# Dummy products in TensorE's gaps at the head of a transformer block, and the first norm's two rows spread ahead of the first modulation chunk

## The chip, the cores and the metric

One Trainium2 chip; the kernel runs on all 8 cores at once, each of which computes the same first stages for all 512 tokens and the output of 64 tokens of its own. No core waits for another. The metric is the device time of one execution in microseconds: that of its slowest core. All shapes are fixed, and all data are float32.

## The reference

The block has three parts (a feed-forward network, a token mixer, a second feed-forward network), each with a modulation computed from a vector c ahead of it and a layer norm behind it. What the change touches is the beginning: the first norm of x, and the first two modulation vectors, from which the first network's input h is made.

```python
x = layer_norm(x, ln_in_g, ln_in_b)
c_act = jax.nn.silu(c)
for l in range(DEPTH):
    ada = (c_act @ w_ada[l] + b_ada[l]).reshape(c.shape[0], 3, 3, D_MODEL)
    mod = lambda i, j: ada[:, i, j][:, None, :]
    h = x * (1.0 + mod(0, 1)) + mod(0, 0)
    x = layer_norm(ALPHA * x + 0.5 * mod(0, 2) * swiglu(h, ffn1_w_in[l], ffn1_w_out[l]), ln1_g[l], ln1_b[l])
    ...
```

Here x is 512 x 1024, w_ada is 1024 x 9216, and ffn1_w_in is 1024 x 5632. The change adds no term to this and leaves none out.

## The kernel before

The activations lie with the 1024 features on the partitions, in 8 tiles of 128 x 512 (tile m holds features 128 m to 128 m + 127 of all tokens). Each engine has a program of its own, written out by hand in the order of issue; the engines wait for one another by semaphores alone, and each does its instructions strictly in the order of its program. So the place of a call in the TensorE program, which is what the change edits, is the order of the work.

The TensorE program begins with `WARM` = 10 dummy products of a tile of ones with itself, 128 x 128 (L902), into a bank of PSUM whose content nobody reads. A float32 product appears in the trace as two matmul instructions, so these ten are 20.

`first_norm` (L711) then sums x and its squares over the features, by products with a column of ones: for each tile m one product for x (L716) and one for its squares (L718). It waits for the four DMAs of x, two tiles each, and for the squares, which ScalarE (even tiles, L1323) and VectorE (odd tiles, L1722) make. The four products of two tiles write to different 32 partitions of bank 0 and run side by side. VectorE copies the sums to SBUF (`sqsum`, L1724), and `first_norm_columns` (L722, products L726) turns them into columns: the mean and the mean square of each token.

VectorE makes the norm's factors from the columns in small operations of 128 x 4 (L1521 to L1530), with a square root on ScalarE in the middle (L1191). `st[:, 0]`, the mean, is ready with the first of them, and `st[:, 5]`, the reciprocal deviation, with the last. `first_norm_row(i)` (L730, products L733) spreads either of them over all partitions, as a row of 512 tokens: row 0 into bank 2, row 1 into bank 3.

`first_modulation_rows(k)` (L690, products L699) multiplies silu(c) by chunk k of w_ada (`ada_first[k]`, 1 MB, one DMA each), for the 128 features of tile k. ScalarE copies the result (`arow`, L1181), and `first_modulation_cols(k)` (L703, products L707) turns it into two columns. VectorE makes shift and scale from them (`first_columns`, L1729 to L1733).

VectorE's `first_tile(0)` (L1741) takes the mean's row off tile 0 (L1746), then does `first_columns(0)`, then waits for the second row and makes h of tile 0 in two halves (L1755). ScalarE rounds each half to its high part (L1210), and VectorE makes the low part (L1759). With these, and with the first weight panel split into a high and a low part (ScalarE L1170, then GpSimd L626), the products of the first FFN start (L660 to L662). ScalarE's copy of chunk 0 (L1181) stands ahead of its split of panel 0 in its program.

The order of TensorE around the change: `first_norm`, `first_norm_columns`, `first_modulation_rows(0)`, `first_norm_row(0)`, `first_modulation_cols(0)`, `first_norm_row(1)`, `first_modulation_rows(1)`, `WARM_AGAIN` = 2 dummy products (L912), `first_ffn`. SyncE issues all DMAs: x, the identity, then chunks and panels in the order of `FIRST_LOADS`.

Of the kernel before, what the change touches and what calls it, by code (L numbers as in the profile page):

```python
# [28 lines left out]
P = 128  # L29
# [49 lines left out]
FIRST_SPLITS = [[1], [], [2], [3], [], [4], [5], [6]]  # L79
AHEAD = 2  # L80
WARM, WARM_AGAIN = 10, 2
WARM_SUMS = 2

# [164 lines left out]
def build(nc, xT, cols, ada_w, ada1, ffn1_in, ffn1_out, kv_w, w1, w2, pos, ident_in,  # L249
          core_in, dist_in, ln_rows_in, mix_w, gate_w, pool_w, branch_a, branch_b, mixout_w, ffn2_in, ffn2_out, out):  # L250
    with ExitStack() as ctx:
        def at(name, shape, offset, dt=F32):
            return nc.alloc_sbuf_tensor_at(name, shape, dt, offset=offset)
# [73 lines left out]
        ones = at("ones", [P, P], o + 512)  # L327
# [30 lines left out]
        psum = ctx.enter_context(nc.psum_tensor("psum", [P, 8, T], F32))  # L358
# [297 lines left out]
        def _(pe):  # L656
# [33 lines left out]
            def first_modulation_rows(k):  # L690
                b = 6 + k % 2
                pe.wait_ge(ada0_landed[k], 16)
                if k == 0:
                    pe.wait_ge(cpad_made, 1)
                if k >= 2:
                    pe.wait_ge(first_mod, k - 1)
                for r in range(KT):
                    q = r % 4
                    ins = pe.matmul(psum[32 * q:32 * q + 32, b, 0:2 * P], cpad[:, r, :],  # L699
                                    ada_first[k][:, r, :], start=(r < 4), stop=(r >= 4))  # L700
                ins.then_inc(first_rows, 1)

            def first_modulation_cols(k):  # L703
                b = 6 + k % 2
                pe.wait_ge(first_rows_taken, k + 1)
                for i in range(2):
                    ins = pe.matmul(psum[:, b, 2 * P + 2 * i:2 * P + 2 * i + 2], arow[:, k, P * i:P * i + P],  # L707
                                    ones[:, 0:2], start=True, stop=True)
                ins.then_inc(first_cols, 1)

            def first_norm():  # L711
                for m in range(KT):
                    if m % 2 == 0:
                        pe.wait_ge(x_landed[m // 2], 16)
                    q = 32 * (m % 2)
                    pe.matmul(psum[q:q + 32, 0, :], ones[:, 0:32], X[:, m, :], start=(m < 2), stop=(m >= 6))  # L716
                    pe.wait_ge(x_squared if m % 2 else sq_done, m // 2 + 1)
                    ins = pe.matmul(psum[64 + q:96 + q, 0, :], ones[:, 0:32], hbuf[:, m, :],  # L718
                                    start=(m < 2), stop=(m >= 6))
                ins.then_inc(x_summed, 1)  # L720

            def first_norm_columns():  # L722
                pe.wait_ge(pick_made, 5)
                pe.wait_ge(x_sums_taken, 1)
                for t in range(TT):
                    ins = pe.matmul(psum[:, 1, 2 * t:2 * t + 2], sqsum[:, t * P:(t + 1) * P], pick[:, :],  # L726
                                    start=True, stop=True)
                ins.then_inc(x_stats, 1)

            def first_norm_row(i):  # L730
                pe.wait_ge(stats_small, i + 1)
                for t in range(TT):
                    ins = pe.matmul(psum[:, 2 + i, t * P:(t + 1) * P], st[:, (0, 5)[i], t:t + 1].broadcast_to([P, P]),  # L733
                                    ident[:, :], start=True, stop=True)
                ins.then_inc(rows_ready, 1)
# [162 lines left out]
                            k += 1  # L898

            pe.wait_ge(memset_done, 1)  # L900
            for i in range(WARM):
                pe.matmul(psum[:, 7, 0:P], ones[:, :], ones[:, :], start=True, stop=True)  # L902
            first_norm()
            first_norm_columns()
            first_modulation_rows(0)
            pe.wait_ge(ident_landed, 16)
            first_norm_row(0)
            first_modulation_cols(0)
            first_norm_row(1)
            first_modulation_rows(1)  # L910
            for i in range(WARM_AGAIN):
                pe.matmul(psum[:, 1, 0:P], ones[:, :], ones[:, :], start=True, stop=True)  # L912
            first_ffn()
            keys(0)
            own_inputs()
# [90 lines left out]
            for g in range(GROUPS):  # L1006
                for kt in range(HID_T):
                    ins = pe.matmul(psum[0:N_CMP, 0, 320 + 64 * g:384 + 64 * g],
                                    hidden[:, 2 * kt + 1, 32 * g:32 * g + N_CMP], w2s[:, 1, kt, :],
                                    start=(kt == 0), stop=(kt == 1))  # L1010
# [4 lines left out]
            for i in range(N_PAIRS):  # L1015
# [3 lines left out]
                                start=True, stop=True)  # L1019
# [18 lines left out]
            for s in range(4, NU + 2):  # L1038
# [8 lines left out]
                if s == 4:  # L1047
# [3 lines left out]
                    for g in range(4):  # L1051
                        ins = pe.matmul(psum[:, 1, OWN * g:OWN * (g + 1)], w[:, g * P:(g + 1) * P], means[:, g, :],
                                        start=True, stop=True)
# [37 lines left out]
            def keep_clock(n, b):  # L1091

                for _ in range(n):
                    pe.matmul(bank(b, P), ones[:, :], ident[:, :], start=True, stop=True)

            def own_totals(n, b):

                pe.wait_ge(fold_made, 1)
                pe.wait_ge(own_squared, n)
                pe.matmul(psum[:, b, 0:2], fold_rows[:, :], own_st[:, 0:2], start=True, stop=True).then_inc(ln_totals, 1)  # L1100

            def spread(r, b):

                for p in (0, OWN):
                    ins = pe.matmul(psum[p:p + OWN, b, :], ones[p:p + 1, 0:OWN], ln_src[p:p + 1, r, :], start=True, stop=True)
                ins.then_inc(rows_turned, 1)
# [6 lines left out]
            spread(0, 4)  # L1114
            keep_clock(WARM_SUMS, 2)
            own_totals(1, 0)
# [988 lines left out]
```

## Time and profile before

| what | us |
|---|---|
| median of 3 runs without a profile | 592.8 |
| lowest and highest of them | 592.55, 599.6 |
| the profiled execution, slowest core | 595.15 |
| span of its slowest core (core 4), first to last instruction | 593.4 |
| spans of all 8 cores | 587.7 to 593.4 |

In a timeline row "x8" are eight instructions that follow one another, and the time beside the start is that from the first one's start to the last one's end.

### The profile page before, as it was taken

Reading aid. Unit: us, or ns where it says so; the run is one execution under the profiler, and the core shown is the slowest. Engines: PE = TensorE matmul, PEld = TensorE weight load, DVE = VectorE, ACT = ScalarE, POOL = GpSimd, SP = SyncE. Lnnn points to the kernel's source line nnn. Section 1 sums busy time; section 2 is a strip of 40 time slices with the busy share of each in tenths; the row PEclk is TensorE's granted clock in tenths of the full one; section 3 lists DMA queues with packets and bytes.
Section 4 is the critical chain, followed back from the end, with each engine's and each line's share of the span. In section 5 each row is a group of like instructions: output and inputs, shape, how many; then the busy total and the mean of one; then the engine's idle time right before and its main releaser. Section 6 shows DMA issues by size and latency. Waiting matters only on the chain.

```text
span 593.4 us, 7897 instructions; the slowest of 8 cores (587.7 to 593.4 us)
## 1 busy us (share of the span) xinstructions
PE 570.8 (96%) x3147; PEld 414.0 (70%) x3147; DVE 290.7 (49%) x487; ACT 184.0 (31%) x280; POOL 203.8 (34%) x104
## 2 busy tenths in 40 slices
PE   6999999999999999999999999999999999999963
PEld 3677887887887887887887887898597554333311
DVE  3454489787466566566454472258531622311002
ACT  3444833323223323324222221238421433300010
POOL 0332455474454454453644454346351000000000
PEclk9799999999999999999999999999999999899998
DMA  8992666766566466456556982738998999999992
GB/s 222 345 328 90 200 184 218 257 215 223 162 209 213 147 208 213 159 193 204 191 192 221 292 287 79 240 107 247 295 279 271 307 335 335 308 342 330 312 344 79
DMA packets 49769, 139.18 MB, mean 235 GB/s; under 512 B 5314, under 2 KB 10306, under 8 KB 48450
## 3 DMA queue, kind: packets, MB, share of 16 engines
q1 hardware_dynamic: 49588, 138.60, 72.9%
q8 instruction: 25, 0.41, 0.3%
q10 hardware_dynamic: 144, 0.08, 0.1%
q14 instruction: 12, 0.10, 0.1%
HBM read 138.39 MB, written 0.26 MB: 234 GB/s over the span
## 4 chain that ended last, share of the span: by engine, by line
PE 86%; DMA 8%; DVE 2%; ACT 2%; issue 1%; SPq 0%; POOL 0%; DVEq 0%
PE psum L660 21%; PE psum L661 21%; PE psum L662 21%; PE psum L770 10%; DMA ring<-in_ffn_out 6%; DMA ada_first<-in_ada 2%; PE psum L699 2%; PE psum L935 1%; PE psum L810 1%; PE psum L803 1%; PE psum L678 1%; PE psum L733 1%; PE psum L825 1%; PE psum L829 1%; PE psum L824 1%; PE psum L986 1%
## 5 line engine op out<-in xcount | busy, mean ns | idle before, releaser
L626 POOL TENSOR_TENSOR w_lo<-raw,w_hi 128x1024 fp32r<-128x1024 f32 x74 | 187.1, 2529 | 230.6 <-ACT w_hi L1170 230.5
L660 PE MATMUL psum<-h_hi,w_hi 128*128 128x512 f32 x352 | 138.6, 394 | 0.0
L661 PE MATMUL psum<-h_lo,w_hi 128*128 128x512 f32 x352 | 137.1, 390 | 0.0
L662 PE MATMUL psum<-h_hi,w_lo 128*128 128x512 f32 x352 | 137.1, 389 | 0.0
L1646 DVE SCALAR_TENSOR_TENSOR acc<-ada_raw,cact,acc 128x512 f32<-128x512 f32 x98 | 109.9, 1155 | 40.6 <-DMA ada_raw<-in_ada_w 40.3
L1170 ACT ACTIVATE w_hi<-raw 128x1024 fp32r<-128x1024 f32 x74 | 78.0, 1054 | 93.2 <-PE psum L662 71.4
L660 PEld LDWEIGHTS psum<-h_hi,w_hi 128*128 128x128 f32 x352 | 66.1, 188 | 17.6 <-issue 4.1
L662 PEld LDWEIGHTS psum<-h_hi,w_lo 128*128 128x128 f32 x352 | 66.1, 188 | 14.0
L661 PEld LDWEIGHTS psum<-h_lo,w_hi 128*128 128x128 f32 x352 | 66.1, 188 | 13.2
L660 PE MATMUL psum<-act_hi,w_hi 128*128 128x512 f32 (+1 forms) x198 | 73.0, 368 | 0.0
L662 PE MATMUL psum<-act_hi,w_lo 128*128 128x512 f32 (+1 forms) x198 | 72.4, 366 | 0.0
L661 PE MATMUL psum<-act_lo,w_hi 128*128 128x512 f32 (+1 forms) x198 | 72.4, 365 | 0.0
L660 PEld LDWEIGHTS psum<-act_hi,w_hi 128*128 128x128 f32 x198 | 37.3, 189 | 7.2 <-issue 1.2
L1234 ACT ACTIVATE act_hi<-scr 128x512 fp32r<-128x512 f32 x21 | 13.3, 633 | 91.4 <-DVE scr L1668 91.4
L662 PEld LDWEIGHTS psum<-act_hi,w_lo 128*128 128x128 f32 x198 | 37.3, 189 | 6.1
L661 PEld LDWEIGHTS psum<-act_lo,w_hi 128*128 128x128 f32 x198 | 37.4, 189 | 5.8
L770 PE MATMUL psum<-ring,h 128*64 128x512 f32 (+1 forms) x96 | 40.7, 579 | 0.5 <-DMA ring<-in_ffn_out 0.4
L771 PE MATMUL psum<-ring,h 128*64 128x512 f32 (+1 forms) x96 | 40.7, 579 | 0.0
L1663 DVE SCALAR_TENSOR_TENSOR scr<-scr,psum 128x512 f32<-128x512 f32 x22 | 15.0, 683 | 44.4 <-ACT scr L1240 44.4
L770 PEld LDWEIGHTS psum<-ring,h 128*64 128x64 f32 x96 | 13.1, 141 | 25.7 <-issue 24.3
L770 PE MATMUL psum<-ring,actT 128*64 128x512 f32 x44 | 20.7, 600 | 6.4 <-DMA ring<-in_ffn_out 6.4
L1240 ACT ACTIVATE scr<-psum 128x512 f32<-128x512 f32 x22 | 13.0, 593 | 42.0 <-PE psum L662 42.0
(304 smaller groups left out, 695.8 us busy)
## 6 DMA issues: line engine op xcount, KB each, us to landing
ada_raw<-in_ada_w SPq DMA_DIRECT2D x112, 256.0 KB, 4.7
raw<-in_ffn_in SPq DMA_DIRECT2D x44, 512.0 KB, 4.2
ring<-in_ffn_in SPq DMA_DIRECT2D x32, 512.0 KB, 13.8
ring<-in_mix_w SPq DMA_DIRECT2D x24, 512.0 KB, 7.5
ring<-in_ffn_out SPq DMA_DIRECT2D x22, 512.0 KB, 16.5
ada_first<-in_ada SPq DMA_DIRECT2D x8, 1024.0 KB, 14.5
raw<-in_ffn_out SPq DMA_DIRECT2D x16, 448.0 KB, 3.9
ring<-in_ffn_in SPq DMA_DIRECT2D x16, 384.0 KB, 15.5
```

Of the source, the lines that this page charges most:

```text
L626: gp.tensor_tensor(w_lo[:, p % 4, :], raw[:, p % 2, :], w_hi[:, p % 4, :].bitcast(F32), ALU.subtract).then_inc(split_done, 1)
L660: pe.matmul(o_, w_hi[:, wslot, ws], xh, start=first, stop=False)
L661: pe.matmul(o_, w_hi[:, wslot, ws], xl, start=False, stop=False)
L662: return pe.matmul(o_, w_lo[:, wslot, ws], xh, start=False, stop=last)
L699: ins = pe.matmul(psum[32 * q:32 * q + 32, b, 0:2 * P], cpad[:, r, :], ada_first[k][:, r, :], start=(r < 4), stop=(r >= 4))
L770: pe.matmul(psum[0:OWN, b, 0:half], tokens, w[:, col:col + half], start=first, stop=last)
L771: return pe.matmul(psum[OWN:2 * OWN, b, 0:half], tokens, w[:, col + half:col + width], start=first, stop=last)
L1170: act.activation(w_hi[:, p % 4, :], raw[:, p % 2, :], ACT.Copy).then_inc(split_hi, 1)
L1234: act.activation(act_hi[:, c - 1, :], scr[:, (c - 1) % 2, :], ACT.Copy).then_inc(act_hi_done, 1)
L1240: act.activation(scr[:, c % 2, :], bank(b), ACT.Tanh, scale=0.5).then_inc(tanh_done, 1)
L1646: dve.scalar_tensor_tensor(a, ada_raw[:, b, :], sc, a, ALU.mult, ALU.add).then_inc(ada_used, 1)
L1663: dve.scalar_tensor_tensor(scr[:, c % 2, :], scr[:, c % 2, :], 1.0, bank(b), ALU.add, ALU.mult).then_inc(gated, 1)
```

## The change

A helper `warm(n, b)` issues n dummy products into bank b. In `first_norm` five of them are issued behind tile 1's products and one behind tile 3's (`WARM_X`); five more (`WARM_STATS`) follow the last product of the sums, ahead of `first_norm_columns`. The first norm's row 0 is spread ahead of the first modulation chunk's products, and row 1 ahead of its columns: `first_norm_row(0)`, `first_modulation_rows(0)`, `first_norm_row(1)`, `first_modulation_cols(0)`. The two existing groups of dummies keep their number and place. No other engine's program changes.

```diff
+WARM_X, WARM_STATS = {1: 5, 3: 1}, 5
...
+            def warm(n, b):
+                for i in range(n):
+                    pe.matmul(psum[:, b, 0:P], ones[:, :], ones[:, :], start=True, stop=True)
+
             def first_norm():
                 for m in range(KT):
...
                     ins = pe.matmul(psum[64 + q:96 + q, 0, :], ones[:, 0:32], hbuf[:, m, :],
                                     start=(m < 2), stop=(m >= 6))
+                    if m in WARM_X:
+                        warm(WARM_X[m], 7)
                 ins.then_inc(x_summed, 1)
+                warm(WARM_STATS, 7)
...
             pe.wait_ge(memset_done, 1)
-            for i in range(WARM):
-                pe.matmul(psum[:, 7, 0:P], ones[:, :], ones[:, :], start=True, stop=True)
+            warm(WARM, 7)
             first_norm()
             first_norm_columns()
-            first_modulation_rows(0)
             pe.wait_ge(ident_landed, 16)
             first_norm_row(0)
+            first_modulation_rows(0)
+            first_norm_row(1)
             first_modulation_cols(0)
-            first_norm_row(1)
             first_modulation_rows(1)
-            for i in range(WARM_AGAIN):
-                pe.matmul(psum[:, 1, 0:P], ones[:, :], ones[:, :], start=True, stop=True)
+            warm(WARM_AGAIN, 1)
             first_ffn()
```

## Rows read from the trace of the kernel before

**Rows 1.** The page's part 4, the chain that ended last, by engine.

```profile
PE 86%; DMA 8%; DVE 2%; ACT 2%; issue 1%; SPq 0%; POOL 0%; DVEq 0%
```

**Rows 2.** Timeline of core 4: start, duration (us), engine, line, operation, [idle before it].

```profile
14.80 1.02 PE L726 MATMUL psum<-pick,sqsum 128*128 128x2 f32 x8 [0.88 <-DVE sqsum L1724]
15.87 0.16 DVE L1521 COPY st<-psum 128x4 f32<-128x4 f32 x1 [1.21 <-PE psum L726]
...
16.61 1.15 PE L699 MATMUL psum<-ada_first,cpad 128*32 128x256 f32 x16 [0.78 <-DMA ada_first<-in_ada]
...
17.68 2.08 PE L733 MATMUL psum<-ident,st 128*128 128x128 f32 x8
...
24.66 0.48 PE L660 MATMUL psum<-h_hi,w_hi 128*128 128x512 f32 x1
```

**Rows 3.** Timeline of core 0, the same columns.

```profile
9.62 1.06 PE L718 MATMUL psum<-hbuf,ones 128*32 128x512 f32 x1 [1.32 <-ACT hbuf L1323]
...
10.48 1.06 PE L718 MATMUL psum<-hbuf,ones 128*32 128x512 f32 x1
...
16.94 1.02 PE L726 MATMUL psum<-pick,sqsum 128*128 128x2 f32 x8 [0.90 <-DVE sqsum L1724]
...
17.89 1.07 PE L699 MATMUL psum<-ada_first,cpad 128*32 128x256 f32 x16
...
18.89 1.16 PE L733 MATMUL psum<-ident,st 128*128 128x128 f32 x8
...
19.62 0.16 DVE L1530 SCALAR_TENSOR_TENSOR st<-psum,st 128x4 f32<-128x4 f32 x1
...
19.89 0.51 PE L707 MATMUL psum<-ones,arow 128*128 128x2 f32 x4
...
20.25 1.14 PE L733 MATMUL psum<-ident,st 128*128 128x128 f32 x8
...
20.69 0.21 DVE L1729 SCALAR_TENSOR_TENSOR mod<-psum,first_b,colv 128x1 f32<-128x1 f32 x1
...
21.07 0.21 DVE L1733 SCALAR_TENSOR_TENSOR mod<-psum,colv,mod 128x1 f32<-128x1 f32 x1
...
21.43 0.88 DVE L1755 SCALAR_TENSOR_TENSOR psum<-X,mod,psum 128x256 f32<-128x256 f32 x2
...
23.45 0.50 PE L660 MATMUL psum<-h_hi,w_hi 128*128 128x512 f32 x1 [0.42 <-DVE h_lo L1759]
```

**Rows 4.** L743 on core 0, then on core 4: duration ns min/median/max, first and last start.

```profile
L743 PE MATMUL psum<-ident,scr x8: 272/272/273, 394.2 to 405.2; 128*128 128x128 f32 x8
...
L743 PE MATMUL psum<-ident,scr x8: 272/273/273, 394.9 to 405.9; 128*128 128x128 f32 x8
```

**Rows 5.** Spans of single cores, with the mean granted clock.

```profile
core 0: 591.3 us, clock 0.986
...
core 3: 591.3 us, clock 0.990
core 4: 593.4 us, clock 0.986
```

**Rows 6.** Stretches of core 4: busy us by engine, granted clock, DMA share, GB/s.

```profile
16.00:18.00 2.00, 1.39 (x17) 0.73 (x18) 1.22 (x8) 0.36 (x2) 0.00 (x0) 0.87 1.03 365
18.00:20.00 2.00, 2.00 (x11) 2.00 (x11) 0.20 (x1) 1.13 (x2) 0.79 (x1) 0.50 1.00 334
```

**Rows 7.** Stretches of core 0, the same columns.

```profile
8.00:10.00 2.00, 0.68 (x5) 0.20 (x8) 1.89 (x8) 1.99 (x3) 0.00 (x0) 0.61 0.92 259
...
14.00:16.00 2.00, 2.00 (x14) 0.27 (x6) 0.00 (x0) 0.00 (x0) 0.00 (x0) 0.69 1.01 344
```

**Rows 8.** Timeline of core 3.

```profile
11.86 1.06 PE L718 MATMUL psum<-hbuf,ones 128*32 128x512 f32 x1
...
16.30 1.02 PE L726 MATMUL psum<-pick,sqsum 128*128 128x2 f32 x8 [0.88 <-DVE sqsum L1724]
...
22.82 0.50 PE L660 MATMUL psum<-h_hi,w_hi 128*128 128x512 f32 x1
```

## The prediction

> **What bounds the kernel now.** I read four views, in this order: the chain of work that ended last, the spans of the cores, then the head of single cores instruction by instruction, and the granted clock in short stretches of it.
>
> The chain says which engine to follow: TensorE carries 86% of it and DMA 8% [rows 1]. The change touches only the first 25 us, so the question is how much later or earlier the long run of products in the first FFN begins, and whether that difference reaches the end. It does: from the first product (L660) to the first transposes of the second norm (L743) core 0 takes 394.2 - 23.45 = 370.75 us and core 4 takes 394.9 - 24.66 = 370.24 us [rows 2, 3, 4]. A core that starts its products 1.2 us later is still 0.7 us behind 370 us on. I carry every shift of the first product to the end of its core one to one.
>
> The kernel's time is that of its slowest core. Core 4 ends last at 593.4 us; cores 0 and 3 stand 2.1 us below it at 591.3 [rows 5]; none of the other five is later than these two. The run took 595.15 us, 1.75 us more than that span, and the median of the runs without a profile, 592.8 us, is 2.35 us below it. Without core 4's lead the slowest span would be 591.3, and 591.3 + 1.75 = 593.05 is close to the median.
>
> Why core 4 is last stands in its head [rows 2, 6]. Its eight products of the norm columns (L726) start at 14.80, the first modulation chunk's products (L699) wait 0.78 us for their DMA until 16.61, and in the stretch 16 to 18 us the granted clock falls (0.87 on average, 0.50 from 18 us on: 1.2 GHz in place of 2.4). The four products that spread the norm's first row (L733) then take 2.08 us; on core 0 at full clock 1.16 us [rows 3]. From L726 to the first FFN product core 4 takes 24.66 - 14.80 = 9.86 us, core 0 takes 23.45 - 16.94 = 6.51 us.
>
> Core 0 has its half clock earlier: 0.61 on average over 8 to 10 us, so from about 8.4 us, and 0.69 over 14 to 16 us, so full again at about 15.2 us [rows 7]. That is while it sums x and its squares: its passes of four products lie 0.86 us apart and take 1.06 us each [rows 3]. Core 3 is also at half there: 1.06 us at 11.86 [rows 8]. So each core has its slow stretch at its own place.
>
> **The change, part by part.** I count from t, the start of L726 on a core, and call the first FFN product f.
>
> *The new order.* Before, on core 0 [rows 3], TensorE runs without a gap: L726, L699 from 17.89, L733 from 18.89, the columns L707 from 19.89, the second L733 from 20.25. The columns' results go to VectorE (L1729 to L1733, 20.69 to 21.28) while TensorE is still spreading the second row, so they are hidden. VectorE starts h at 21.43 (L1755), which is t + 4.49, and f follows 2.02 us later.
>
> After, the columns come behind both rows, and VectorE's three small operations have nothing to hide behind. The sum: from L726 to the end of the copy of the mean 15.87 + 0.16 - 14.80 = 1.23 us [rows 2], 0.05 for the hand-over (the second L733 ends at 21.39 and L1755 starts at 21.43), row one 1.00 (18.89 to 19.89), L699 1.00 (17.89 to 18.89), row two 1.00, L707 0.51 to its end, 0.05, VectorE's columns 0.59, 0.05: 5.48. The second row's own input is ready at 19.62 + 0.16 = t + 2.84, and row two starts only at t + 3.28, so that is not waited for. h starts at t + 5.48 in place of t + 4.49, and f is t + 7.50 in place of t + 6.51: **0.99 us later** at full clock. Bounds: nothing, if L1755 were held by something else anyway, and 0.36 + 0.59 + 0.51 = 1.46, the whole of issue, columns and tail. Behind f hangs the same on all cores. ScalarE's copy of chunk 0 and its split of the first panel come later too, since L699 comes later by 1.3 us; on core 0 that copy is over well ahead of f before, and I cost it at nothing, its cover being that same VectorE path; if the cover were gone it would be a few tenths.
>
> What the order gives back is the wait for a late chunk 0: on core 4 L699 waits until 16.61, t + 1.81; after, it is not due before t + 2.28, and row one fills the wait.
>
> *Dummies behind the sums (five).* A 128x128 product costs 1.00 / 4 = 0.25 us at full clock [rows 3] and 2.08 / 4 = 0.52 at half [rows 2]; by core 0's passes (1.06 against about half) I take 0.47 at half. Five cost 1.25 us. They run while VectorE copies the sums, a gap of 0.88 us on core 4 and 0.90 on core 0 (the idle time in L726's row) [rows 2, 3]. So L726 starts 1.25 - 0.88 = 0.37 us later. Behind them on TensorE is L726 and all that follows; VectorE waits for it. Bounds: 0 to 0.5.
>
> By the Trainium skill (TensorE: Matmul & The Clock Gate, Back-to-back issue gap) 128 columns take 56 ns at full clock; five such would cost an estimated 0.28 us and be hidden wholly. The row of 1.00 us for four float32 products contradicts this price, and the sum goes by the row.
>
> *Dummies behind tiles 1 and 3 (five and one).* On core 4, at full clock, tiles arrive slower than the products need them; 1.25 + 0.25 us fill waits, I take 0, bounds 0 to 0.3. On core 0 the clock falls at 8.4 us, before the first product on squares at 9.62, so before any of these dummies can be issued: the fall stays. Its passes run back to back, so dummies push them: 5 x 0.47 = 2.35 us, less the half of it (1.18) that the pushed products get back because they now run after 15.2 us at full clock, plus 0.25: 1.42 us, and 1.25 - 0.90 = 0.35 behind the sums: t moves by about **1.7 us**. Bounds 0.35 (clock back early) and 2.95 (nothing got back). For core 3, also at half while it sums, I take 1.2, between 0.37 and 1.7, nearer to core 0.
>
> *The clock of the statistics' stage.* On core 4 the dummies and row one fill the two gaps of 0.88 and 0.78 us after which its clock fell, so I take full clock there: t' = 14.80 + 0.37 = 15.17, f = 15.17 + 7.50 = 22.67, 2.0 us earlier than 24.66.
>
> **Sum.** Core 4: 593.4 - 2.0 = 591.4. Core 0: 591.3 + 1.7 + 1.0 = 594.0. Core 3: 591.3 + 1.2 + 1.0 = 593.5. The slowest goes from core 4's 593.4 to core 0's 594.0: +0.6 against this execution (595.75 with what lies around the span). In a run in which no core stands out as core 4 does, it goes from 591.3 to 594.0: +2.7. Since the profiled execution shows all eight cores, I weigh it two thirds: 0.4 + 0.9 = **+1.3 us**, 592.8 + 1.3 = **594.1 us**. Both ends give a range of its own of 593.0 to 595.8. A measurement of this kernel can tell about 2%, 12 us, from no change: this is no change by that.
>
> **Rivals.** *Faster: full clock on every core through the whole head.* For it: the dummies lie just where TensorE waits, and core 4 fell after such waits. Against: core 0 fell before any could run [rows 3, 7]. Then core 3 moves by 0.37 + 0.99 = 1.36 to 592.65. Core 0's stream of 15.2 - 9.62 = 5.6 us at half would shrink by 2.8, and with six dummies (1.5), 0.35 and 0.99 added it stays at 591.3; core 4 ends at 591.4. The slowest goes from 593.4 to 592.65: 592.8 - 0.75 = **592.05 us**. A rule of the Trainium skill stands behind it (TensorE: Matmul & The Clock Gate, Part 1): the throttled state is the default and activity releases it. The trace agrees on core 4, whose idle stretches came ahead of the fall, and no run yet shows what dummies do.
>
> *Slower by more: the clock falls ahead of the first FFN product.* After the new order TensorE has done L699 of chunk 1 and the two last dummies at about t + 4.7 + 1.0 + 0.5 = t + 6.2 and waits until t + 7.5: a gap of 1.3 us where core 0 had 0.42 (L660's row) [rows 3]. For it: core 4 fell after 0.88 and 0.78. Against: the stage ahead of it is denser now. Core 0's half clock held from 8.4 to 15.2 us, 6.8 us [rows 7]; with products back to back that loses up to 3.4 us, a shorter fall 1. I take 2.2: 594.1 + 2.2 = **596.3 us**. It decides where such a fall meets a core near the last.
>
> *The change doesn't do what it says: core 4's clock falls all the same.* Then it ends at 593.4 + 0.37 + 0.99 = 594.8, +1.4: **594.2 us**, the forecast's time by another way.
>
> **How the numbers follow.** Forecast 0.5, faster 0.2, slower by more 0.17, fall stays 0.13. The range takes the faster case in and a core 4 that moves by its full 2.0 in part (591.0), and on the other side most of the fall ahead of the first product (597.0). Nothing here is worth 12 us: faster by over 2% 0.01, within 2% 0.98, slower by over 2% 0.01.
>
> **What would show it.** Right: on a core at full clock L1729 runs after the second L733 and alone, and f - t is near 7.5 us; L726 starts behind a dummy, not behind VectorE's copy; on a core with half clock during the sums, t is later than 17.5 us; on none is the clock at half between L726 and L699. Wrong: f - t of 6.5 or less at full clock (the order costs nothing), all cores at full clock from 9 us on (the faster rival), or a granted clock of 0.50 in the first FFN products (the slower one).

## The result and the profile after

The change made the kernel slower: 596.83 us against 593.25 on the same chip, median of 22 runs each, a ratio of 1.0055 with an interval of 1.0043 to 1.0067. That is about +3.3 us where +1.3 was predicted; by the 2% bound it is no change. 596.83 lies just inside the forecast's whole range, which ends at 597.0, and outside the 593.0 to 595.8 that its sum gave. Three of the 22 runs after, 653.9 to 668.1 us at a lower granted clock on one die, are left out of the ratio. The profiled execution took 598.77 us.

Below, t is the start of the norm columns' products and f the first FFN product, as in the prediction. In the kernel after, the line numbers are a few higher: L734 are the columns' products (L726 before), L741 the rows (L733), L700 the first chunk's products (L699), L708 its columns (L707), L714 the dummies, L661 the first FFN product (L660).

The spans of the cores, which answer to [rows 5]:

```profile
core 0: 591.0 us, clock 0.988
core 1: 592.0 us, clock 0.986
core 2: 596.9 us, clock 0.985
core 3: 590.8 us, clock 0.989
core 4: 593.2 us, clock 0.987
core 5: 588.9 us, clock 0.990
core 6: 591.4 us, clock 0.986
core 7: 595.2 us, clock 0.990
```

Core 4, which was last before, is third now. Core 2 is last, and core 0, which the forecast had last at 594.0, ended at 591.0. The timeline of core 4, which answers to [rows 2]:

```profile
11.11 2.50 PE L714 MATMUL psum<-ones 128*128 128x128 f32 x10
...
17.61 1.38 PE L714 MATMUL psum<-ones 128*128 128x128 f32 x10
17.75 0.69 DVE L1730 COPY sqsum<-psum 128x512 f32<-128x512 f32 x1 [5.52 <-PE psum L723]
...
18.83 0.95 PE L734 MATMUL psum<-pick,sqsum 128*128 128x2 f32 x8
19.82 0.16 DVE L1527 COPY st<-psum 128x4 f32<-128x4 f32 x1 [1.38 <-PE psum L734]
...
20.13 1.13 PE L741 MATMUL psum<-ident,st 128*128 128x128 f32 x8 [0.35 <-DVE st L1527]
...
21.19 1.07 PE L700 MATMUL psum<-ada_first,cpad 128*32 128x256 f32 x16
...
22.19 1.16 PE L741 MATMUL psum<-ident,st 128*128 128x128 f32 x8
...
23.18 0.51 PE L708 MATMUL psum<-ones,arow 128*128 128x2 f32 x4
...
23.73 0.22 DVE L1735 SCALAR_TENSOR_TENSOR mod<-psum,first_b,colv 128x1 f32<-128x1 f32 x1 [1.53 <-PE psum L708]
...
24.46 0.88 DVE L1761 SCALAR_TENSOR_TENSOR psum<-X,mod,psum 128x256 f32<-128x256 f32 x2
...
26.48 0.50 PE L661 MATMUL psum<-h_hi,w_hi 128*128 128x512 f32 x1 [1.15 <-DVE h_lo L1765]
```

Read it from t: L734 at 18.83, and f at 26.48, 7.65 us later. It is 7.65 us on every one of the eight cores, where before it was 6.51 to 9.86. The columns' small operations (L1735) now run alone, behind both rows, and TensorE waits 1.15 us ahead of its first product. But t itself, 14.80 before, is 18.83: the five dummies (ten instructions) behind tile 1 took 2.50 us. The clock of core 4 says why, in the view of [rows 6]:

```profile
8.00:10.00 2.00, 0.74 (x3) 0.19 (x6) 1.59 (x5) 1.71 (x3) 0.00 (x0) 0.60 0.91 285
10.00:12.00 2.00, 2.00 (x10) 0.89 (x5) 1.15 (x2) 1.09 (x2) 0.00 (x0) 0.50 1.07 411
...
14.00:16.00 2.00, 2.00 (x14) 0.45 (x10) 0.00 (x0) 0.00 (x0) 0.00 (x0) 0.70 1.08 342
16.00:18.00 2.00, 2.00 (x19) 0.65 (x12) 0.25 (x1) 0.00 (x0) 0.00 (x0) 1.00 0.92 295
```

It falls to 0.50 in a stretch in which TensorE was busy 0.74 of 2 us, stays there while x is summed, and is at 1.00 from 16 us on. This core had its fall behind t before; now it has it ahead of t, on top of the dummies. Core 0, the prediction's example for half clock there, had the full clock at that place this time, and its five dummies took 1.38 us:

```profile
10.56 1.38 PE L714 MATMUL psum<-ones 128*128 128x128 f32 x10
...
16.36 0.95 PE L734 MATMUL psum<-pick,sqsum 128*128 128x2 f32 x8
...
24.01 0.50 PE L661 MATMUL psum<-h_hi,w_hi 128*128 128x512 f32 x1 [1.15 <-DVE h_lo L1765]
```

So there are two kinds of cores: t is 16.4 on cores 0 and 5, and 18.5 to 18.8 on cores 2, 3, 4, 6 and 7 (17.8 on core 1). The mean of t went from 15.88 to 17.96, that of f from 23.25 to 25.61.

Does it reach the end? At the second norm's transposes (L751 here, answering to [rows 4]), on core 4 and then on core 2:

```profile
L751 PE MATMUL psum<-ident,scr x8: 272/273/332, 397.2 to 408.6; 128*128 128x128 f32 x8
...
L751 PE MATMUL psum<-ident,scr x8: 272/272/273, 398.3 to 409.3; 128*128 128x128 f32 x8
```

From f to there core 4 took 397.2 - 26.48 = 370.7 us, 0.5 more than before. The others took 370.2 to 370.7, except core 2 with 398.3 - 26.41 = 371.9: at 104 us its TensorE waited 1.50 us for VectorE's sum of a later modulation chunk. Behind that the ends no longer follow f: cores 2 and 3 began 0.24 us apart and ended 6.1 us apart.

### The profile page after: what moved, and what is told of

Read it like the earlier page. It is cut to its first block, busy times and chain, and to the rows that moved or that the text cites. A ratio compares the mean times of both kernels' runs of the same rounds, so it can differ in the third digit from the quotient of the medians.

```text
span 596.9 us, 7941 instructions; the slowest of 8 cores (588.9 to 596.9 us)
## 1 busy us (share of the span) xinstructions
PE 573.9 (96%) x3169; PEld 415.9 (70%) x3169; DVE 284.9 (48%) x487; ACT 183.7 (31%) x280; POOL 202.5 (34%) x104
## 4 chain that ended last, share of the span: by engine, by line
PE 82%; DMA 8%; DVE 5%; ACT 3%; issue 2%; POOL 1%; DVEq 0%; SPq 0%; ACTq 0%
PE psum L661 19%; PE psum L663 18%; PE psum L662 18%; PE psum L778 13%; DMA ada_raw<-in_ada_w 4%; DMA ring<-in_ffn_out 3%; PE psum L818 1%; DVE acc L1652 1%; PE psum L941 1%; DMA colv<-in_cols 1%; PE psum L700 1%; PE psum L811 1%; PE psum L714 1%; PE psum L679 1%; PE psum L833 1%
## 5 line engine op out<-in xcount | busy, mean ns | idle before, releaser
L661 PE MATMUL psum<-h_hi,w_hi 128*128 128x512 f32 x352 | 138.6, 394 | 1.2 <-DVE h_lo L1765 1.2
L661 PEld LDWEIGHTS psum<-h_hi,w_hi 128*128 128x128 f32 x352 | 66.0, 188 | 19.0 <-issue 4.1
L661 PE MATMUL psum<-act_hi,w_hi 128*128 128x512 f32 (+1 forms) x198 | 73.0, 369 | 0.0
L661 PEld LDWEIGHTS psum<-act_hi,w_hi 128*128 128x128 f32 x198 | 37.3, 189 | 7.2 <-issue 1.2
L778 PE MATMUL psum<-ring,h 128*64 128x512 f32 (+1 forms) x96 | 41.4, 588 | 0.0
L779 PE MATMUL psum<-ring,h 128*64 128x512 f32 (+1 forms) x96 | 41.4, 588 | 0.0
L778 PE MATMUL psum<-ring,actT 128*64 128x512 f32 x44 | 20.6, 600 | 6.3 <-DMA ring<-in_ffn_out 6.3
```

Of the source, the lines that this page charges most:

```text
L661: pe.matmul(o_, w_hi[:, wslot, ws], xh, start=first, stop=False)
L778: pe.matmul(psum[0:OWN, b, 0:half], tokens, w[:, col:col + half], start=first, stop=last)
L779: return pe.matmul(psum[OWN:2 * OWN, b, 0:half], tokens, w[:, col + half:col + width], start=first, stop=last)
```

## The experiments

Five runs undo or keep parts of the change, three hold the clock in another way, three look at what a shift is worth at the end, and one repeats the change. They ran on three chips; each ratio is to the kernel before on the same chip. t and f are means over the eight cores of one profile each, that is of one execution. The kernel before, profiled again, is the line that the others stand against.

| kernel | t | f | f - t, lowest and highest | ratio to before |
|---|---|---|---|---|
| before again (e8) | 15.81 | 23.30 | 6.51 to 9.29 | 1.0004 (0.9993 to 1.0016) |
| the change | 17.96 | 25.61 | 7.65 to 7.66 | 1.0055 (1.0043 to 1.0067) |
| the change again (e9) | 18.05 | 25.70 | 7.65 to 7.66 | 1.0044 (1.0023 to 1.0064) |
| new order alone (e1) | 15.47 | 23.98 | 7.72 to 9.33 | 1.0050 (1.0037 to 1.0064) |
| new order alone, again (e10) | 15.53 | 24.26 | 7.72 to 9.34 | 1.0029 (1.0012 to 1.0046) |
| six dummies behind tiles alone (e2) | 17.60 | 25.28 | 6.52 to 9.31 | 1.0041 (1.0027 to 1.0054) |
| five behind the sums alone (e3) | 16.21 | 22.81 | 6.45 to 7.07 | 1.0006 (0.9990 to 1.0021) |
| order and five behind the sums (e5) | 16.04 | 23.70 | 7.65 to 7.66 | 1.0010 (1.0000 to 1.0019) |
| early dummies, old order (e4) | 15.30 | 22.23 | 6.51 to 7.49 | 1.0001 (0.9992 to 1.0010) |
| e4, order, five behind the sums (e7) | 15.62 | 23.39 | 7.64 to 8.66 | 1.0006 (0.9995 to 1.0018) |
| e4 with a delay ahead of f (e6) | 15.31 | 24.83 | 8.39 to 11.68 | 1.0025 (1.0013 to 1.0036) |
| the change and early dummies (e11) | 16.27 | 23.92 | 7.65 to 7.66 | 1.0019 (1.0003 to 1.0034) |
| e4 with half of each of its last four loads (e12) | 15.28 | 22.83 | 6.64 to 9.84 | 1.0065 (1.0041 to 1.0088) |

**The new order alone.** Against the changed kernel:

```diff
-WARM_X, WARM_STATS = {1: 5, 3: 1}, 5
+WARM_X, WARM_STATS = {}, 0
```

> All dummies of the change are left out; only the new order of the two rows, the first chunk's products and its columns stays. Theory A (the order costs about 1.1 us on its own, the dummies behind tiles 1 and 3 the rest): on cores at full clock from L734 (the norm columns) to the first FFN product 7.6 us, where the kernel before has 6.5; t (the norm columns' start) as before, 14 to 17 us; time 0.6 to 1.1 us above the kernel before, ratio 1.001 to 1.002. Rival B (the dummies cost all of it): the same time as the kernel before within 0.3 us, and 6.5 us from the columns to the first product.

It cost more than expected, so I ran it again:

> The new order alone, without dummies, once more: its first five runs gave 1.005 with the first product at 24.0 us on average, more than kernels with a later one. A (the time follows the head; the clock's fall behind the norm's columns varies from run to run and was frequent there): 1.0015 to 1.003. B (the order without dummies costs more than its head shows): 1.004 or more again.

The second ratio lies at the upper end of the first theory's range. Its timeline, core 0, shows what the order does without dummies:

```profile
14.89 1.02 PE L734 MATMUL psum<-pick,sqsum 128*128 128x2 f32 x8 [0.88 <-DVE sqsum L1730]
16.27 1.97 PE L741 MATMUL psum<-ident,st 128*128 128x128 f32 x8 [0.35 <-DVE st L1527]
18.16 1.83 PE L700 MATMUL psum<-ada_first,cpad 128*32 128x256 f32 x16
...
24.22 0.50 PE L661 MATMUL psum<-h_hi,w_hi 128*128 128x512 f32 x1 [1.15 <-DVE h_lo L1765]
```

TensorE has waited 0.88 us ahead of L734 and 0.35 ahead of L741, and then L741 and L700 take 1.97 and 1.83 us in place of 1.13 and 1.07: f - t is 9.33. On five of the eight cores it is 9.3 here, on four in the first run of it; the other cores have 7.72. So the order costs 7.72 - 6.51 = 1.2 us at full clock, and does not by itself keep the clock up. Why the first run, with five executions, was 3 us slower with an f only 0.7 us later stays open.

**The dummies alone, in the old order.** First those behind tiles 1 and 3, then those behind the sums. In both the calls of the rows and the chunk stand as in the kernel before; the diffs leave that part out:

```diff
-WARM_X, WARM_STATS = {1: 5, 3: 1}, 5
+WARM_X, WARM_STATS = {1: 5, 3: 1}, 0
...
```

> Only the dummies behind tiles 1 and 3 of the sums (five and one) are added, in the old order. Theory A: wherever the clock is at half while x is summed the five dummies take 2.1 to 2.5 us and t is later by 1.5 to 2 us, to 17.5 to 18.5; on cores at full clock there t moves by 0.5 at most. From t to the first product 6.5 us at full clock. Time 1.5 to 2.5 us above the kernel before, ratio 1.0025 to 1.004. Rival B (the order costs all of it): within 0.5 us of the kernel before. Rival C (these dummies bring the clock back early and pay for themselves): t no later than 17 on any core.

```diff
-WARM_X, WARM_STATS = {1: 5, 3: 1}, 5
+WARM_X, WARM_STATS = {}, 5
...
```

> Only the five dummies behind the sums are added, in the old order. Theory A: the norm columns start 0.25 to 0.4 us later on every core, and no core has half clock between them and the first FFN product, so that stretch is 6.5 us on every core whose first chunk has landed (8 to 10 us on three cores of the kernel before). The slowest core is then set by the sums: time from 0.7 us below to 0.4 above the kernel before, ratio 0.999 to 1.0007. Rival (five dummies don't hold the clock there): some core still shows 8 us or more, time 0.3 above.

The six dummies give nearly all of the change's loss alone: t moves by 1.8 us and the time by 0.0041 x 595 = 2.4 us. The clock still falls behind t on some cores (f - t to 9.31). The five behind the sums do the opposite: f - t is at most 7.07, the granted clock of no core falls between t and f, f comes 0.5 us earlier, and the time does not change.

**The change without the six.**

```diff
-WARM_X, WARM_STATS = {1: 5, 3: 1}, 5
+WARM_X, WARM_STATS = {}, 5
```

> The change without the six dummies behind tiles 1 and 3: new order and the five dummies behind the sums. A (the terms of the prediction add, each carried to the end): full clock from the norm's columns on every core, first FFN product 7.6 to 7.7 us behind their start, that start at 14.6 to 17.8 us as with the five dummies alone, mean of the first product near 23.9 us; ratio 1.0025 (1.0015 to 1.0035), so that the rest up to the whole change's 1.0055 is the six dummies'. B (the order costs more than its place in the head, whatever the clock does): ratio 1.0045 or more, although no clock falls. C (the six dummies cost nothing, their delay lies beside other work): ratio 1.0055 as for the whole change.

Nearest the first theory, but below its range: 0.6 us, for an f that is 0.4 us later. f - t is 7.65 everywhere, as in the whole change. The six dummies are what lies between this and the whole change: 1.0044 to 1.0055 less 1.0010, or 2.0 to 2.7 us, for 25.6 - 23.70 = 1.9 us of f.

**Dummies ahead of the fall.** Where the clock falls early it does so while TensorE waits for the squares of tile 0, ahead of the place of any dummy of the change. Here three dummies stand in that wait and three more ahead of x ("early dummies" below); the others of the change are left out, and the order is the old one:

```diff
-WARM, WARM_AGAIN = 10, 2
-WARM_X, WARM_STATS = {1: 5, 3: 1}, 5
+WARM, WARM_AGAIN = 13, 2
+WARM_X, WARM_STATS = {}, 0
...
                     pe.matmul(psum[q:q + 32, 0, :], ones[:, 0:32], X[:, m, :], start=(m < 2), stop=(m >= 6))
+                    if m == 0:
+                        warm(3, 7)
...
```

> None of the change's dummies; thirteen in place of ten at the start and three new ones between tile 0's product with x and the wait for its squares, in the old order. Theory A (the clock falls at about 8 to 9 us because TensorE waits for x and for the squares ahead of any dummy of the change): with dummies in that wait the clock is at full from about 9 us on on nearly all cores, the sums end when x has landed, t is 14 to 16.5 us, time 0.5 to 1.5 us below the kernel before, ratio 0.9975 to 0.999. Rival (dummies there don't hold the clock either, or come at half clock and delay the squares' products): the same time or up to 1 us more.

The head came out as expected and the time did not. Core 0:

```profile
7.39 0.94 PE L714 MATMUL psum<-ones 128*128 128x128 f32 x6
8.77 0.62 PE L725 MATMUL psum<-hbuf,ones 128*32 128x512 f32 x1 [0.44 <-ACT hbuf L1331]
```

The three in the wait take 0.94 us of its 1.4, and the passes behind them take 0.62 us and less where they took 1.06 [rows 3]. All eight cores kept the full clock to f, and f came 1.07 us earlier than in before again. That is one execution: e12 below has the same head, there the clock fell behind t on cores 2 and 4, and f came only 0.47 us earlier. What the six early dummies do hold is the clock of the sums: in none of the five profiles with them does a pass over the squares take over 0.85 us, where in the two profiles of before such passes stand on five and seven of the eight cores. The time stayed where it was; the section below takes that up.

**The same with the change on top.** First with the order and the five behind the sums, then with the whole change:

> Three dummies in the first tile's gap, five behind the sums, and the new order; none behind tiles 1 and 3. A: full clock on every core through the whole head, 7.6 to 7.7 us from the norm's columns to the first product, first product at 23.3 us on average against 22.2 with the old order; ratio 1.002 (1.001 to 1.003), the order's own cost with the clock held. If order and delay are one thing, its ratio lies on the line between the early dummies (1.0001) and the same with the fixed delay, at the place of its first product. B (the order costs more than its place in the head): 1.004 or more.

> The whole change, and three dummies in the first tile's gap, so that the clock should not fall while x is summed. A (the six dummies behind tiles 1 and 3 are dear because they run at half clock, at 0.49 us each, and hold back the passes behind them): five of them take 1.38 us in place of 2.5, about 0.7 us of them lies in the wait for the next tiles of x, so the norm's columns start at 16.2 to 16.8 us on average in place of 18.0 and the first product at 23.9 to 24.5; ratio 1.0015 (1.0005 to 1.003), with three dummies more than the change. B (they cost their place in the program whatever the clock): first product at 25.3 us or later, ratio 1.0035 or more.

The mean f of both came out by the first theory (23.39 and 23.92), the ratio of e7 a little below its range. But e7 did not have the full clock on every core: on core 3 it fell at about 8 us, ahead of the three dummies, which started at 9.60 and took 1.65 us, and core 7 had a fall just ahead of f that the part on the rivals comes back to. In e11 the five dummies behind tile 1 take 1.38 us on every core, as here on core 4:

```profile
10.80 1.38 PE L714 MATMUL psum<-ones 128*128 128x128 f32 x10
...
16.60 0.95 PE L736 MATMUL psum<-pick,sqsum 128*128 128x2 f32 x8
...
24.25 0.50 PE L661 MATMUL psum<-h_hi,w_hi 128*128 128x512 f32 x1 [1.15 <-DVE h_lo L1767]
```

From e7 to e11 the same six dummies cost 0.53 us of f (0.65 without e7's fall on core 7), where from e5 to the change they cost 1.9. Six dummies more make the change's head shorter by 1.8 us and its ratio smaller, 1.0019 beside 1.0044 on one chip, though the two intervals overlap. That the six delay the head as far as they do because they run at half clock is shown by these f; that the time follows is likely by the ratios.

**What a shift is worth at the end.** Against e4:

```diff
-WARM, WARM_AGAIN = 13, 2
+WARM, WARM_AGAIN = 13, 12
```

> The kernel with three dummies in the first tile's gap and the old order, and ten more dummies just ahead of the first FFN product, a delay of the same size on every core: 10 x 0.24 = 2.4 us less a gap of up to 0.4, so the first product at 24.0 to 24.4 us on average in place of 22.2. A (a shift of the first product is carried one to one to the end): against the kernel before, 1.0001 + 2.0 / 595 = 1.0035 (1.0025 to 1.0045). B (a shift shared by all cores is taken up later, where the loads of the last stage are the bound): 1.001 or less.

The first theory's number, at its lower edge, though f came at 24.83 and not at 24.0 to 24.4. The early dummies did not hold the clock everywhere this time: on cores 0, 3 and 4 it fell behind t, on core 3 f - t is 11.68. Against e4 itself this f is 2.6 us later and the ratio 0.0024 higher, 1.4 us.

> The whole change, on the chip of the other experiments. First product at 25.6 us on average, 7.65 us behind the norm's columns on every core, and the clock at half while most cores sum x. A (the time follows the mean place of the first product, and what is later than in the kernel before is carried): 25.6 - 23.3 = 2.3 us, ratio 1.004 (1.003 to 1.0055). B (the change costs something that its head does not show): 1.006 or more.

The change has its loss on another chip too. By f, 25.70 - 23.30 = 2.4 us, and by the ratio 2.6: the head accounts for it.

> The kernel before itself, for its profile beside the others on one chip. Ratio 1.000 (0.9988 to 1.0012). First product at 23.25 us on average as in the profile of before, with the clock at half on some cores between the norm's columns and the first product. A (the last stage is shared within pairs of neighbouring cores): in a pair the core whose first product comes earlier by over 0.3 us ends earlier. B (the difference within a pair comes from elsewhere): no such order.

Pairs of neighbouring cores (0 and 1, 2 and 3, ...) behave as the first theory says here. The profiles of the two kernels and e1 to e11 hold 52 pairs; in 45 of them the two f lie over 0.3 us apart, and in 44 of these the later core also ends later. What the pair does to the time shows in e4, in stretches of its last stage (busy us of PE, PEld, DVE, ACT, POOL; then granted clock, DMA share, GB/s), cores 0 and 1:

```profile
core 0: us, PE busy (x) PEld busy (x) DVE busy (x) ACT busy (x) POOL busy (x), PEclk, DMA share, GB/s
...
520.00:540.00 20.00, 20.00 (x92) 6.36 (x90) 3.61 (x6) 2.18 (x5) 0.00 (x0) 0.99 1.01 338
...
575.00:580.00 5.00, 3.30 (x16) 0.77 (x12) 0.00 (x0) 0.03 (x1) 0.00 (x0) 1.00 0.99 379
580.00:585.00 5.00, 3.86 (x18) 1.11 (x18) 0.00 (x0) 0.00 (x0) 0.00 (x0) 1.00 0.28 116
...
core 1: us, PE busy (x) PEld busy (x) DVE busy (x) ACT busy (x) POOL busy (x), PEclk, DMA share, GB/s
...
520.00:540.00 20.00, 20.00 (x94) 6.41 (x92) 1.80 (x3) 1.68 (x3) 0.00 (x0) 1.00 1.01 336
...
575.00:580.00 5.00, 3.92 (x20) 0.96 (x16) 0.00 (x0) 0.00 (x0) 0.00 (x0) 1.00 0.17 62
580.00:585.00 5.00, 0.59 (x4) 0.30 (x2) 3.15 (x11) 0.93 (x3) 0.00 (x0) 0.82 0.00 0
```

Both cores' DMA is busy all the time, at 336 to 338 GB/s each, and core 1 is done with its loads some 5 us ahead of core 0, though its f was only 0.39 us ahead. Core 0 moves 379 GB/s once core 1 has stopped. Core 1 ends at 588.2 and core 0 at 594.2. By the Trainium skill (HBM Reference, Specifications (TRN2)) the two cores of a pair share about 716 GB/s; the 674 that these rows add up to lie near it. Over the runs of that chip the mean of all eight spans was 590.96 with e4 and 591.67 before, but the two cores of a pair lay 4.18 us apart in place of 2.58 (means of 11 and 20 runs), and the slowest core came out at 593.95 and 594.01. So the cores ended 0.7 us earlier on average, about what an f that is 0.47 to 1.07 us earlier (e12 and e4) would give, and the slowest core ended no earlier.

I tried to show the cause by taking load off the last stage. This kernel is e4 without half of the weights of the last four loads:

```diff
+                if i >= N_RING - 4:
+                    sp.dma_start(ring[ring_slot(i)][0:P // 2, 0:width], src[0:P // 2, :]).then_inc(
+                        ring_landed[landed_sem(i)], 16)
+                    return
```

> The kernel with three dummies in the first tile's gap (ratio 1.0001, though its first product comes 1.1 us earlier), with the last four loads of weights cut to their upper 64 of 128 rows: 1.05 MB less on each core, 2.1 MB on a pair of neighbouring cores, and as much left out of the last products' weights (the lower halves are what the buffers held before). In the last 130 us a pair moves about 670 GB/s together and the later of its cores still waits 6.0 us in all for these loads. A (the later core of a pair ends when the pair's loads are done): 2.1 MB / 670 GB/s = 3.1 us off the slowest core, ratio 0.995 (0.994 to 0.9965). B (the slowest core's end is set by its own products, the loads only accompany them): 0.999 or more.

Neither theory's number: 1.0065 (1.0041 to 1.0088). Half the rows did not land sooner. Core 3, the four loads and two of the waits for them:

```profile
DMA to landing us min/median/max: 17.9/19.3/20.6
```

```profile
577.00 0.64 PE L784 MATMUL psum<-ring,actT 128*64 128x512 f32 x1 [1.64 <-DMA ring<-in_ffn_out]
...
581.03 1.09 PE L784 MATMUL psum<-ring,actT 128*64 128x512 f32 x1 [2.09 <-DMA ring<-in_ffn_out]
```

They took 17.9 to 20.6 us, where the last four whole loads of the same core in e4 took 17.8 to 18.8, and behind a wait of 2.09 us the first product took 1.09 us in place of 0.64, at a granted clock of 0.66 over 580 to 585 us. The Trainium skill (SBUF — State Buffer, Door 1: The DMA port swizzle) says that partitions 0 to 63 reach only half of the ports; the landing times agree, and I should have cut columns. So this kernel tells nothing of the two theories, and that the shared loads cause the pairs' difference stays argued, from the rows and the order of the ends, and not shown.

No version was faster than the kernel before: e3, e4 and e7 stand level with it, and below the change.

## Why the prediction was right and where it missed

**The order: right, 0.15 us short.** f - t was forecast as 7.50 at full clock and is 7.65, 1.14 above the 6.51 of before where the forecast had 0.99. (Between kernels with the same dummies, e5 and e3, the order costs 7.65 - 6.45 = 1.20.) The rows of core 4 have the difference: the hand-over to row one took 20.13 - 19.98 = 0.15 in place of 0.05, row one 1.06 in place of 1.00, the columns' operations to h 24.46 - 23.73 = 0.73 in place of 0.64; the step to the end of the mean's copy took 1.15 in place of 1.23.

**The dummies behind the sums: right, and smaller.** From the start of VectorE's copy of the sums to L734 it is 18.83 - 17.75 = 1.08 us, where before it was 14.80 - 13.97 = 0.83: 0.25 us in place of 0.37. The copy before, on core 4:

```profile
13.97 0.69 DVE L1724 COPY sqsum<-psum 128x512 f32<-128x512 f32 x1 [1.14 <-PE psum L718]
```

**The clock behind t: right.** No core of the change, in either profile, has an f - t above 7.66, and e3, e5 and e1 show that the dummies behind the sums do this and the order does not.

**The dummies behind tiles 1 and 3: the step that failed.** "On core 4, at full clock, tiles arrive slower than the products need them [...] I take 0." Core 4 was at half clock there this time. For a core at half clock the forecast was t 16.94 + 1.7 = 18.64, and five cores came out at 18.50 to 18.83: the size was right. What was wrong was to read the clock's place as a property of the core from one profile. Where this fall meets a core varies. Counted by passes over the squares that took over 0.85 us, cores 0, 3, 5 and 7 do half of theirs or more at half clock in both profiles of before; in the profile of e3, whose program is the same up to there, it is cores 2, 4, 5 and 7; in the two of the change the first five dummies ran wholly or partly at half clock on six cores each, core 4 always among them and core 0 never. The forecast had core 4 gain 2.0 us; its f came 1.82 later. With that alone the forecast's own sum gives 26.48 + (593.4 - 24.66) + 1.75 = 597.0 us, beside a measured 596.83. That these two lie so near is luck: core 4 itself ended at 593.2, and core 2, which no term of the forecast named, was last. Luck is also part of why the time lies inside the range: its upper end stood for a fall of the clock ahead of the first FFN product, which came on no core of this profile.

**The carry: right for 395 us, too simple for the end.** Up to the second norm every shift was kept within 0.5 us, but for core 2's wait of 1.50. From there the ends of a pair of cores move further apart than their f, by the loads that they share, as I argue above and have not shown: f later by 2.4 us cost 2.6 to 3.3, and an earlier f (e3, e4) gave nothing. For this change, where most cores move the same way, the error was 0.2 to 0.9 us.

**The rivals.** Full clock through the whole head did not come with the change, since the fall while x is summed comes ahead of its first dummy; e4 made that head, and the time it was priced at (-0.75) did not follow. The fall of the clock behind the new gap of 1.15 us came on one core of the sixteen in the change's two profiles: core 1 of e9, from 28 us on, after its first products:

```profile
26.00:28.00 2.00, 1.06 (x6) 0.92 (x7) 1.47 (x3) 1.10 (x3) 0.55 (x1) 1.00 0.07 29
28.00:30.00 2.00, 2.00 (x8) 1.63 (x8) 1.79 (x5) 1.05 (x2) 0.87 (x1) 0.60 1.09 297
30.00:32.00 2.00, 2.00 (x6) 1.56 (x6) 0.40 (x2) 1.45 (x2) 1.80 (x1) 0.55 0.97 264
32.00:34.00 2.00, 2.00 (x22) 0.95 (x21) 1.67 (x3) 0.21 (x1) 0.00 (x0) 1.00 1.03 307
```

The clock is at half for parts of two stretches, which loses less than the 2.2 us that this rival assumed, and that core did not end last (593.6 of 596.9). A fall ahead of f, with the new order, stands in e7 on core 7. There the second chunk's products (L700) waited for their DMA, the granted clock was 0.57 over 22 to 26 us, and f - t is 8.66 in place of 7.65:

```profile
21.88 1.60 PE L700 MATMUL psum<-ada_first,cpad 128*32 128x256 f32 x16 [1.40 <-DMA ada_first<-in_ada]
23.41 1.22 PE L714 MATMUL psum<-ones 128*128 128x128 f32 x4
24.29 0.77 PE L661 MATMUL psum<-h_hi,w_hi 128*128 128x512 f32 x1
```

So this rival's mechanism is there, on few cores, and was worth 1.0 us of f on that one. The last rival, core 4's fall behind t as before, did not come.

## What to carry to other kernels

A dummy product can hold a clock that is still up, and where the clock is already down it costs nearly double (2.50 us for five in place of 1.38): put it into the wait ahead of the fall, and count what stands behind it in the engine's program at the lower clock. Read where the clock falls from several executions and all cores, as a number of cores and not as a core's name. And ask of a gain at the head whether the stage that ends the kernel is one in which cores share something: there the slowest core may keep none of it.

## What the runs showed of the hardware that was not expected

- Five dummies took 1.38 us at full clock and 2.50 at half. Three in the wait for the squares, with three more ahead of x, kept every pass over the squares at full clock in five profiles (e4, e6, e7, e11, e12). Up to f they held it on all eight cores of e4; behind t it still fell on three cores of e6 and two of e12.
- Two neighbouring cores whose first products lay 0.39 us apart ended 6.0 us apart (e4, cores 0 and 1), the later one last, in a stage where both loaded at about 337 GB/s.
- Loads of 64 rows landed no sooner than loads of 128 (the last four on core 3: 17.9 to 20.6 us in e12, 17.8 to 18.8 in e4).
